# Order of ScalarE and VectorE work and placement of projection matmuls in three attention stages

## What was changed

ACT takes both groups of projection results and copies the transposed blocks of unit s minus `look` before it waits for the minimum and makes the exponentials of unit s; before, the exponentials came ahead of the second group and of the copies. DVE takes the first group of projection results out ahead of the minimum of unit s; before, behind the minimum and the reciprocals. `fill_plan` no longer spends an even budget per half step: it walks the programs of PE, ACT, DVE and POOL with durations, and puts a projection matmul where that walk has PE idle, or where the even pace asks for it. A PSUM bank that held a gate projection is free for PE after ACT's part, no longer only after DVE's. The diff, cut to its core:

```diff
-    WIDE_US, TILE_US, PAIR_US, BURST_US, LAG_US = 0.866, 0.109, 0.117, 0.3, 1.0
+    WIDE_US, TILE_US, PAIR_US, BURST_US, SIGNAL_US, PE_LAG_US = 0.866, 0.109, 0.117, 0.2, 0.08, 0.17
+    AHEAD, BEHIND, NEAR, CAP = 4, (2.6, 0.0), 0, 2.4
...
-    def fill_plan(plan, jobs, lead, free_banks):
-
-
-
-
-
-        steps, cost = plan["steps"], plan["cost"]
+    def fill_plan(plan, jobs, lead, free_banks, staged_after=()):
+        units, bursts, steps, look = (plan[n] for n in ("units", "bursts", "steps", "look"))
...
-                allowance[s] = max(0.0, level - cost[s])
+                pace[s] = max(0.0, level - cost[s])
             start = end
-
-        free, budget, now = {}, 0.0, 0.0
-        spots = {}
-        ended, bank_of, x = {}, {}, 0
+        aim = list(itertools.accumulate(pace))
...
+        at = dict(pe=0.0, act=0.0, dve=0.0, pool=0.0)
+        x, done = 0, 0.0
+
+        def run(engine, us, *after):
+            at[engine] = max([at[engine], *(t + SIGNAL_US for t in after)]) + us
+            return at[engine]
...
+        def bank_free(b):
+            if b not in owner:
+                return 0.0
+            what, n = owner[b]
+            if what == "unit":
+                return exped.get(n, math.inf) + SIGNAL_US
+            if (n, 0) not in act_ready:
+                return math.inf
+            return SIGNAL_US + max(act_ready[n, 0], dve_ready.get((n, 0), 0.0) if not jobs[n].get("gate") else 0.0)
...
+        def may_put(s):
+            j, m = work[x]
+            if m == jobs[j]["mm"] - 1 and s < jobs[j]["not_before"]:
+                return None
+            if m:
+                return bank_of[j]
+            soon = {b for u in units[max(0, s):max(0, s) + 6 + (jobs[j]["mm"] == KT) * 4] for b in range(u["bank"], u["bank"] + u["banks"])}
+            banks = [b for b in free_banks(s, jobs[j]) if b not in soon]
+            b = min(banks, key=lambda b: (bank_free(b) > at["pe"] + SIGNAL_US, banks.index(b) if bank_free(b) <= at["pe"] + SIGNAL_US else bank_free(b)))
+            return None if bank_free(b) == math.inf else b
+
+        def fill(half, until):
+            s, begun = half // 2, at["pe"]
+            while x < len(work):
+                bank = may_put(s)
+                if bank is None:
+                    break
+                j, m = work[x]
+                idle = until - at["pe"]
+                held = bank_free(bank) - at["pe"] if m == 0 else 0.0
+                if due[j] > s + NEAR:
+                    if held > max(0.1, 0.5 * idle) or at["pe"] > begun + CAP:
+                        break
+                    if done > aim[s] + (AHEAD if idle > 0.4 * jobs[j]["us"] else -BEHIND[half % 2]):
+                        break
+                put(half, bank)
...
+        for s in range(-1, steps):
+            evacuate("act", 2 * s)
+            evacuate("dve", 2 * s)
+            if 0 <= s < len(units):
+                u = units[s]
+                unit_after[s] = take(range(u["bank"], u["bank"] + u["banks"]), "unit", s)
+                ready = [exped[n] if what == "unit" else max(act_ready[n, 0], dve_ready.get((n, 0), 0.0)) for what, n in unit_after[s] if what == "unit" or (n, 0) in act_ready]
+                qk[s] = run("pe", plan["scores"][s], *ready) + PE_LAG_US
+                maxed[s] = run("dve", sum(0.16 + 0.00117 * p["n"] + (0.0 if u["tr"]["bias"] else 0.1) for p in u["parts"]), qk[s])
...
+            here = [n for n, b in enumerate(bursts) if b["step"] == s]
+            turn = units[s - look]["groups"] if 0 <= s - look < len(units) else []
+            wants = [copied[bursts[n]["g_end"] - 1] for n in here] or ([scaled[s - look]] if turn else [])
+            fill(2 * s, max(wants, default=0.0) + SIGNAL_US)
...
+                turned[grp["g"]] = run("pe", 0.06 + TILE_US * len(grp["tiles"]), scaled[s - look], copied.get(grp["g"] - 2, 0.0)) + PE_LAG_US
+                copied[grp["g"]] = run("act", 0.04 + 0.00087 * P * len(grp["tiles"]), turned[grp["g"]]) + PE_LAG_US / 2
+            if 0 <= s < len(units):
+                exped[s] = run("act", sum(0.21 + 0.00087 * p["n"] for p in units[s]["parts"]), maxed[s])
+            evacuate("dve", 2 * s + 1)
...
+            fill(2 * s + 1, nxt)
...
-                elif budget < job["us"] / 2:
-                    break
...
-        job["gate"], job["lag"] = True, LAG_US + 0.6
+        job["gate"], job["act_us"] = True, 1.0
...
                                 pe.wait_ge(fill_act, act_n[n, 0])
-                                if (n, 0) in dve_n:
+                                if (n, 0) in dve_n and not jobs[n].get("gate"):
                                     pe.wait_ge(fill_dve, dve_n[n, 0])
...
                     evacuate(2 * s)
+                    evacuate(2 * s + 1)
+                    if 0 <= s - look < NU:
+                        for grp in units[s - look]["groups"]:
+                            act.wait_ge(tr_done, grp["g"] + 1)
+                            if grp["old"] is not None:
+                                act.wait_ge(pv_done, grp["old"] + 1)
+                            w = len(grp["tiles"]) * P
+                            nc.scalar.activation(pt_sb[:, grp["cell"] * P:grp["cell"] * P + w], PS[:, TP[grp["g"] % 2], 0:w],
+                                                 ACT.Copy).then_inc(ev_done, 1)
                     if 0 <= s < NU:
                         u = units[s]
                         act.wait_ge(max_done, s + 1)
@@ -890,15 +971,6 @@
                             ins = nc.scalar.activation(p_sb[:, p["p"]:p["p"] + w], part_logits(u, p), ACT.Exp, scale=-1.0,
                                                        bias=negmax[:, p["col"]:p["col"] + 1], accum_out=rowsum[:, p["col"]:p["col"] + 1])
                         ins.then_inc(exp_done, 1)
-                    evacuate(2 * s + 1)
-                    if 0 <= s - look < NU:
-                        for grp in units[s - look]["groups"]:
-                            act.wait_ge(tr_done, grp["g"] + 1)
-                            if grp["old"] is not None:
-                                act.wait_ge(pv_done, grp["old"] + 1)
-                            w = len(grp["tiles"]) * P
-                            nc.scalar.activation(pt_sb[:, grp["cell"] * P:grp["cell"] * P + w], PS[:, TP[grp["g"] % 2], 0:w],
-                                                 ACT.Copy).then_inc(ev_done, 1)
...
                 for s in range(-1, steps):
+                    evacuate(2 * s)
                     if 0 <= s < NU:
                         u = units[s]
...
-                    evacuate(2 * s)
                     for n in bursts_at.get(s, []):
                         b = bursts[n]
...
-        job["dve_after_act"], job["lag"] = True, 3.0
+        job["dve_after_act"], job["act_us"], job["dve_us"] = True, 1.0, 1.5
```

More of the change, by code:

```diff
@@ L21 @@
+import itertools
 import math
@@ L561, in unit_plan @@
             b["step"] = b["units"][-1] + look + 1
+            b["pairs"] = tracks[b["k"]]["halves"] == 2
             b["before"] = sum(o["units"][-1] < b["units"][0] for o in outs if o is not b)
@@ L575, in unit_of @@
         return of[-1] if last else of[0]
-    def fill_plan(plan, jobs, lead, free_banks):
-        steps, cost = plan["steps"], plan["cost"]
+    def fill_plan(plan, jobs, lead, free_banks, staged_after=()):
+        units, bursts, steps, look = (plan[n] for n in ("units", "bursts", "steps", "look"))
+        cost = plan["cost"]
         todo = [j for j, job in enumerate(jobs) if not job.get("bank")]
@@ L588, in fill_plan @@
             due[j] = min(jobs[j]["end_by"], due[todo[todo.index(j) + 1]] if j != todo[-1] else steps)
-        allowance, start, first = [0.0] * steps, 0, lead
+        pace, start, first = [0.0] * steps, 0, lead
         while first < len(work):
@@ L603, in fill_plan @@
             for s in range(start, end):
-                allowance[s] = max(0.0, level - cost[s])
+                pace[s] = max(0.0, level - cost[s])
             start = end
-        free, budget, now = {}, 0.0, 0.0
-        spots = {}
-        ended, bank_of, x = {}, {}, 0
+        aim = list(itertools.accumulate(pace))
+        spots, ended, bank_of, order = {}, {}, {}, []
+        act_at, dve_at, act_ready, dve_ready, filled = {}, {}, {}, {}, {}
+        owner, unit_after, job_after = {}, {}, {}
@@ new lines, in fill_plan @@
+        qk, maxed, exped, coefs, scaled, copied, turned, outs = {}, {}, {}, {}, {}, {}, {}, []
+        at = dict(pe=0.0, act=0.0, dve=0.0, pool=0.0)
[12 more added lines that the diff above has]
+            return SIGNAL_US + max(act_ready[n, 0], dve_ready.get((n, 0), 0.0) if not jobs[n].get("gate") else 0.0)
@@ new lines, in take, with evacuate @@
+        def take(banks, what, n):
+            who = [owner[b] for b in banks if b in owner]
+            owner.update({b: (what, n) for b in banks})
+            return who
+        def evacuate(engine, half):
```

(76 more changed lines are left out.)

## The program it belongs to

```python
for l in range(2):
    h = rms_norm(x, norm_pre[l]); mem_n = rms_norm(mem, mem_norm[l])
    # every attention: logits = q @ k.T * scale (+ bias), p = masked softmax(logits), o = p @ v
    # even: y = concat(o_mla, o_swa, o_mem) * silu(gates) @ w_out
    # odd:  y = concat(g0*o_cmp + g1*o_slc + g2*o_win, o_mem) * silu(gates) @ w_out
    x = x + rms_norm(y, norm_post[l])
```

## The kernel as it stood

| | |
|---|---|
| time, median of 3 executions | 1727.65 us (1725.54 to 1729.64) |
| the profiled execution: own time, span | 1727.56 us, 1725.4 us |
| PE busy | 1612.0 us, 93% |
| PEld busy | 960.4 us, 56% |
| DVE busy | 547.0 us, 32% |
| ACT busy | 609.8 us, 35% |
| POOL busy | 518.8 us, 30% |
| granted PE clock, mean of the span | 0.98 |

### Profiler output for the unedited kernel

How to read it: one execution, slowest core, us unless ns; L and a number is a source line. 1 busy time by engine, 2 the same in 40 slices (tenths; PEclk the granted TensorE clock), 3 DMA queues, 4 the chain that set the end, 5 groups by cost and what they waited for, 6 DMA issues and landing times. The chain is left out here.

```text
span 1725.4 us, 21456 instructions
## 1 busy us (share of the span) xinstructions
PE 1612.0 (93%) x7536; PEld 960.4 (56%) x7536; DVE 547.0 (32%) x1698; ACT 609.8 (35%) x1601; POOL 518.8 (30%) x490
## 2 busy tenths in 40 slices
PE   6998898989899999999999997999989989999998
PEld 6564454545555555544444495656657557557443
DVE  3453434433222222211222301134335334344121
ACT  4122344534333333321111111245445435455200
POOL 0012243434423322320000100356556546556100
PEclk9999899999999999999999998999999999999999
DMA  8411000100310111041110811210010010100321
GB/s 255 105 61 37 21 11 13 22 1 0 92 44 19 31 25 26 1 141 67 49 49 33 222 31 57 54 26 13 1 38 14 2 37 14 26 13 2 123 76 70
DMA packets 110434, 82.97 MB, mean 48 GB/s; under 512 B 51392, under 2 KB 99648, under 8 KB 109920
## 3 DMA queue, kind: packets, MB, share of 16 engines
q1 hardware_dynamic: 107776, 71.82, 15.0%
q0 software_dynamic: 2384, 9.08, 1.8%
q10 hardware_dynamic: 144, 0.49, 0.1%
HBM read 68.27 MB, written 11.01 MB: 46 GB/s over the span
## 5 line engine op out<-in xcount | busy, mean ns | idle before, releaser
L691 PE MATMUL PS<-hT,w_slots 128*128 128x512 f32 x864 | 428.9, 599 | 7.8 <-DVE oT L701 4.6
L929 POOL TENSOR_SCALAR work_odd<-work_odd 128x64 f32<-128x64 f32 (+8 forms) x224 | 265.2, 1200 | 226.6 <-DVE work_odd L996 189.6
L929 POOL TENSOR_SCALAR work<-work 128x256 f32<-128x256 f32 (+7 forms) x160 | 199.8, 1250 | 372.3 <-DVE work L993 372.3
L890 ACT ACTIVATE work_odd<-PS,work_odd 128x64 f32<-128x64 f32 (+8 forms) x224 | 124.1, 557 | 212.8 <-DVE work_odd L975 192.5
L691 PEld LDWEIGHTS PS<-hT,w_slots 128*128 128x128 f32 x864 | 149.7, 192 | 74.5 <-issue 68.4
L975 DVE CUSTOM_DVE_ANT_0 PS<-PS,work_odd 128x64 f32<-128x64 f32 (+4 forms) x192 | 105.3, 559 | 253.0 <-PE PS L834 220.3
L890 ACT ACTIVATE work<-PS,work 128x257 f32<-128x257 f32 (+9 forms) x160 | 92.3, 577 | 233.6 <-DVE work L984 137.8
L1077 PE MATMUL PS<-work,oT 128*128 128x512 f32 x384 | 167.7, 597 | 0.7 <-PEq L761 0.7
L834 PE MATMUL PS<-keys,queries 128*128 128x512 f32 (+4 forms) x512 | 134.4, 385 | 1.0 <-ACT work_odd L890 1.0
L1077 PEld LDWEIGHTS PS<-work,oT 128*128 128x128 f32 x384 | 73.0, 192 | 90.5 <-issue 90.5
L900 ACT ACTIVATE work<-PS 128x256 f32<-128x256 f32 (+3 forms) x192 | 79.6, 431 | 85.3 <-PE PS L862 85.0
(11 more groups left out here) (232 smaller groups left out, 2011.2 us busy)
## 6 DMA issues: line engine op xcount, KB each, us to landing
w_slots<-w_mem_kv SPq DMA_DIRECT2D x16, 512.0 KB, 4.3
w_slots<-w_in_odd SPq DMA_DIRECT2D x13, 512.0 KB, 3.9
work<-x SPq DMA_DIRECT2D x8, 512.0 KB, 8.8
w_slots<-w_in_even SPq DMA_DIRECT2D x8, 512.0 KB, 4.3
w_slots<-w_in_even SPq DMA_DIRECT2D x16, 256.0 KB, 3.8
work<-w_out_even SPq DMA_DIRECT2D x8, 512.0 KB, 6.0
work_odd<-x SPq DMA_DIRECT2D x8, 512.0 KB, 4.4
x_scratch<-work_odd SPq DMA_DIRECT2D x8, 512.0 KB, 2.9
```

The lines of the kernel that those rows point to most:

```text
L691: return nc.tensor.matmul(PS[:, bank, :], w[:, m, :], hT[:, m, cut], start=m == 0, stop=m == KT - 1)
L890: ins = nc.scalar.activation(p_sb[:, p["p"]:p["p"] + w], part_logits(u, p), ACT.Exp, scale=-1.0, bias=negmax[:, p["col"]:p["col"] + 1], ac ...
L929: ins = nc.gpsimd.tensor_scalar(cut, cut, coef[:, p["col"]:p["col"] + 1], None, ALU.mult)
```

## A guess before measuring

The prediction took TensorE (PE) to bound the kernel. Its terms, 26 + 3 + 4 + 3 - 10 = 26 us off 1727.65, gave about 1702 us, with 8 chances in 10 between 1685 and 1724.

## Measured

New time over old: 0.9671, so faster.

The changed kernel takes 1669.75 us (median of 4 executions, 1668.76 to 1670.33) against 1726.6 us for the kernel before on the same chip (4 executions, 1723.22 to 1729.64). The ratio is 0.9671, 95% interval 0.9651 to 0.9690: 57 us faster. The forecast was 1702 us, with a range of 1685 to 1724, so the direction was right, and the gain is over twice the forecast one.

The account below looks back on a forecast made before the run.

Parts of the forecast that it names:

- TensorE bounds the kernel, and what can be won is its idle time: Three attention stages: TensorE is busy nearly throughout, leaving 63.3 us of idle time to win, plus clock lost to idling.
- TensorE's work stays as it is: Three attention stages: the change leaves TensorE's work unchanged, so only idle time and clock can be won.
- Two thirds of the 39 us in which the value products wait for the copies go, 26 us: Bursts of value products: copies placed first need only transposes already done, so 26 of 39.2 us of waits go.
- The gate's bank gives 3 of 4.6 us: Gate projections: freeing the bank after ACT's part removes most of TensorE's 4.6 us wait for DVE's gate; 3 counted.
- The new placement covers 4 us more: Stage starts and between bursts: placed projections cover about 4 us more of TensorE's idle time.
- Later exponentials cost 10 us of new waits: Mostly SWA and NSA: exponentials behind the same step's transposes delay minima, scaling and next transposes, costing 10 us.
- The scenario in which GpSimd starves, at 1742 us: Attention stages: later exponentials starve scaling, transposes wait, adding 50 us against 36 won; slower by over 0.2% had 0.12.
- The clock gives back 3 us: The two stages with the idle time: TensorE's clock, granted 0.97 and 0.99, might give back 3 us.

## Afterwards

### Why the prediction was right in direction and wrong in size

The main cause of the measured 57 us is the order on ScalarE, with the placement built on it. The copies of transposed probabilities, which the value products on TensorE wait for, no longer stand behind exponentials that wait for VectorE's minimum. Done alone in the kernel before, that order took 26.5 us off (1698.9 against 1725.4 us). Taken out of the changed kernel alone, it cost 68 us (1737.8 against 1669.75 us), of which 28 are VectorE's new order, which costs that much only beside ScalarE's old one; with VectorE's old order in both kernels, ScalarE's is worth about 43 us under the new placement (ratio 0.9657 against 0.9909). The placement with the gate's earlier free bank gave 15.7 us on the old orders (1709.7 against 1725.4). On both new orders it gave about 25 us, the step from ratio 0.9818 to 0.9671; of that the gate's bank is 9.1 us, measured by putting its wait back in the changed kernel, and the walk about 16 us by difference, as no run had it by itself.

Point by point:

- *TensorE bounds the kernel, and what can be won is its idle time.* Right for where: 60.8 us came off the MLA and NSA stages, none off SWA. In the three attention stages the idle time fell from 67.8 to 28.7 us, 39.1 us less, where the terms for idle time below add up to 26 + 3 + 4 - 10 = 23.
- *TensorE's work stays as it is.* Wrong for the stages: 16 projection matmuls moved out of them, and 6.8 us of TensorE's busy time with them. It is no gain in itself, as they run in the stretches ahead of MLA and between the layers, which grew by 3.1 us.
- *Two thirds of the 39 us in which the value products wait for the copies go, 26 us.* The mechanism was right. The wait fell by 30.3 us, from 39.2 to 8.9, a little more than was said. ScalarE's order alone left 18.1 us of it; the rest of the fall needed the placement.
- *The gate's bank gives 3 of 4.6 us.* Mis-sized: with its wait put back the kernel took 9.1 us more, with 11.7 us of waits. The row that was read was one of two; 5.1 us more stood at another line, and all 9.7 us went.
- *The new placement covers 4 us more.* As idle time this is about right: of the 39.1 us, 30.3 are the copies, 9.7 the gate and -5.9 the new waits, which leaves 5.0. What was missed is that the placement also shortens the other waits. With both new orders and the old placement the bursts still waited 23.3 us for copies, in the changed kernel 8.9; in device time the placement is worth about 16 us, by the difference above.
- *Later exponentials cost 10 us of new waits.* Somewhat too much. TensorE waits 3.3 us for scaling and 4.4 us for exponentials, 5.9 us more than before. Of that 1.8 us lie in SWA and 1.5 in NSA, where they were expected, and 2.6 in MLA. The scenario in which GpSimd starves, at 1742 us, did not come about.
- *The clock gives back 3 us.* **This is the step that failed most.** TensorE's busy time in the attention stages fell by 21.2 us, of which 6.8 are the matmuls that moved out. In the MLA stage the granted clock rose from 0.96 to 0.99 of 2.4 GHz; over 297.9 and 266.5 us that is 11.9 us lost before and 2.7 us after, a gain of 9 us. In NSA 0.99 of 513.5 us became 1.00, 5 us more, give or take the rounding. So some 14 us are clock. The prediction had the 0.97 and 0.99 in its own rows, which are 9.5 + 2.6 + 5.0 = 17 us lost, and took a sixth of it. The clock did not follow ScalarE's order: with that alone MLA stayed at 0.96. It was 0.99 with VectorE's order added, and also with the placement and the gate's bank alone. Over the whole span the mean rose less, from 0.980 to 0.986, as the stretch ahead of MLA went from 0.97 to 0.94; why is not shown, and the other kernels have 0.94 to 0.97 there.

So the 21.2 us are made up, within the rounding of the clock's rows, of some 14 us of clock and 6.8 us of matmuls that moved.

The Trainium skill, Perfetto Trace Analysis, section "Identifying the Most-Contended Engine", warns that the busy share of TensorE's matmuls is no good measure of the distance from its limit. This case agrees: the same 7536 matmuls were 1612.0 us of busy time before and 1596.1 us after.

Every term was off in the same direction, the gains too small and the new waits too large, so the range of 1685 to 1724 us missed by 15 us. The parts also help one another. ScalarE's order alone (26.5 us) and placement with the gate's bank alone (15.7 us) sum to 42 us, while together, without VectorE's order, they gave 1668.0 us, 3.4% or 60 us. The placement reckons copies to come early, and only ScalarE's new order lets them; that this is why the two help one another is argued, not shown.

VectorE's order, evacuations ahead of minima, was in the change's name and had no term in the sum. It is worth nothing in the changed kernel (1668.0 us without it, 1669.75 with), 5 us with the old placement (14.4 us off MLA, 8.9 us onto NSA), and costs 28 us where the old ScalarE order meets the new placement. In each of these comparisons at least one placement did not reckon with the order it met, so they price the order there, not at its best.

### What to carry to other kernels

On an engine that runs its program in order, put first what the bounding engine waits for next, and behind it what depends on a third engine; then look at whose wait each reordered instruction inherits, as a reorder on one engine may pay only with that on another. When idle time of TensorE goes, count the clock with it: the share below 1.00 in the stage's row times its length is the most that can be won there, and here some 14 of 17 us came. Do not take it as given: with ScalarE's order alone MLA's idle time fell from 27.5 to 17.3 us and its clock stayed at 0.96. Compare work stage by stage before reading a fall in busy time, as a placement can move matmuls across a stage's edge. Take a stage's bounds from the first instruction that belongs to it, and sum every line at which one kind of wait shows, not the largest.

### What the runs showed of the hardware

The clock fell after a short idle time of TensorE. In the MLA stage of the kernel before, TensorE was busy without a break from 343 to 350.8 us. Then it stood for 2.44 us, waiting for VectorE's part of a gate, and the matmuls after that ran at a lower clock. The wait in the timeline and the windows:

```profile
353.21 3.35 PE L1442 MATMUL PS<-work,oT 128*128 128x512 f32 x4 [2.44 <-DVE oT L701]
...
346.00:348.00 2.00, 2.00 (x6) 0.84 (x5) 0.00 (x0) 0.00 (x0) 0.00 (x0) 1.00 0.00 0
348.00:351.00 3.00, 2.77 (x7) 0.95 (x5) 0.19 (x1) 1.08 (x2) 0.00 (x0) 1.00 0.00 0
351.00:355.00 4.00, 1.79 (x3) 0.97 (x4) 2.00 (x4) 1.21 (x2) 1.28 (x1) 0.83 0.00 0
355.00:358.00 3.00, 3.00 (x8) 1.39 (x7) 1.38 (x2) 1.08 (x2) 0.00 (x0) 0.66 0.00 0
...
354.00:357.00 3.00, 3.00 (x8) 1.34 (x6) 0.40 (x1) 0.40 (x1) 0.00 (x0) 0.50 0.00 0
```

An idle time of that length does not always do it. In the NSA stage of the same kernel TensorE stood for 2.84 us, and the clock stayed at 1.00:

```profile
1256.57 0.88 PE L851 MATMUL PS<-work_odd 128*64 128x128 f32 x12 [2.84 <-ACT work_odd L900]
...
1260.00:1264.00 4.00, 4.00 (x12) 1.80 (x11) 0.57 (x4) 0.13 (x1) 0.00 (x0) 1.00 0.00 0
```
